# Dividing the second head's softmax weights on ScalarE instead of VectorE in a hybrid decoder trunk

## What was changed

The second head of a pair (h = 2p + 1) is no longer divided by VectorE. ScalarE multiplies each row by the reciprocal with the scale operand of two copies, in the same place of memory, and gives the same semaphore (p_ready). In ScalarE's list this stands behind the probT copy of the pair before, and ahead of the fqT and fkT copies (step 3), begin_sum (steps 1 and 3), the weight split (steps 0, 2, 4, 5) and yT_hi. The reciprocal itself stays on VectorE.

```diff
@@ block.scalar, mixer
+                def normalise_second(p):
+                    h = 2 * p + 1
+                    eng.wait_ge(rden_done, count(rden_done, l, h + 1))
+                    for t, cols in enumerate((slice(0, P), slice(P, CAUSAL))):
+                        e = eng.activation(prob[:, h % 4, cols], prob[:, h % 4, cols], ACT.Copy,
+                                           scale=rden[:, 1, t:t + 1])
+                    e.then_inc(p_ready, 1)
+
@@
                     if lagged:
                         probs_out(SLOTS[s - 1][1], 1)
+                    if kind == "pair":
+                        normalise_second(p)
                     for i in range(2 if s == FQ_STEP else 0):
@@ block.vector, mixer
                         normalise(l, 2 * p)
                         taps(l, step_taps[2])
                         inverse(l, 2 * p + 1)
-                        normalise(l, 2 * p + 1)
```

## The computation

```python
for l in range(DEPTH):                                   # DEPTH = 2
    h = layer_norm(ALPHA * h + 0.5 * swiglu_ffn(h, ...), ...)
    h = layer_norm(ALPHA * h + hybrid_mixer(h, ...), ...)
    h = layer_norm(ALPHA * h + 0.5 * swiglu_ffn(h, ...), ...)

# hybrid_mixer
proj = x @ w_in                                          # split into conv, forgetting, dilated parts
y = concatenate([conv_module(...), forgetting_attention(...), dilated_attention(...)], axis=-1)
return y @ w_o

# one head of attention, in substance
p = exp(s - max(s)); p = p / sum(p); o = p @ v
```

## Baseline

| | before |
|---|---|
| time, median of 3 runs | 968.86 us |
| the profiled execution's own time | 969.25 us |
| its span in the trace | 967.3 us |
| TensorE (PE) busy | 956.5 us, 99% |
| VectorE (DVE) busy | 659.3 us, 68% |
| ScalarE (ACT) busy | 508.1 us, 53% |
| GpSimd (POOL) busy | 37.0 us, 4% |
| chain that ended last | PE 98%, DVE 1%, DMA 1% |
| mean granted TensorE clock | 0.999 |

### One profiled run, no edit

The page is one execution under the profiler, slowest core; times in us unless marked ns, Lnnn a source line. Parts: engine busy times, 40 slices in busy tenths (PEclk is TensorE's granted clock), DMA queues, the critical chain, the costliest instruction groups (busy, mean ns, idle before and its releaser), DMA issues.

```text
span 967.3 us, 14780 instructions
## 1 busy us (share of the span) xinstructions
PE 956.5 (99%) x5295; PEld 813.7 (84%) x5295; DVE 659.3 (68%) x954; ACT 508.1 (53%) x688; POOL 37.0 (4%) x43
## 2 busy tenths in 40 slices
PE   8999999999999999999999999999999999999997
PEld 5888888889877888888888888888988788888886
DVE  5665655689998565655676565567999876565555
ACT  5554545455674545545455554544557655554541
POOL 0000000011002000000010000002000010000000
PEclk9999999999999999999999999999999999999999
DMA  9756556567325756557555655565763355655551
GB/s 307 248 175 213 178 189 236 193 219 220 132 88 159 233 173 198 192 177 239 170 196 174 210 180 185 199 224 177 240 210 115 122 194 178 195 194 177 194 195 43
DMA packets 124642, 182.32 MB, mean 188 GB/s; under 512 B 6080, under 2 KB 98368, under 8 KB 123840
## 3 DMA queue, kind: packets, MB, share of 16 engines
q1 hardware_dynamic: 123552, 178.91, 56.3%
q0 software_dynamic: 912, 2.88, 1.1%
q10 hardware_dynamic: 144, 0.07, 0.0%
HBM read 178.69 MB, written 1.05 MB: 186 GB/s over the span
## 4 chain that ended last, share of the span: by engine, by line
PE 98%; DVE 1%; DMA 1%; SPq 0%; issue 0%; ACT 0%; DVEq 0%
PE bank L537 30%; PE bank L541 16%; PE ybank L503 10%; PE ybank L509 10%; PE ybank L507 10%; PE bank L476 2%; PE ybank L746 2%; PE ybank L750 2%; PE ybank L751 2%; PE bank L479 2%; PE bank L483 2%; PE bank L430 2%; PE bank L665 1%; PE bank L733 1%; PE ybank L476 1%; PE ybank L479 1%
## 5 line engine op out<-in xcount | busy, mean ns | idle before, releaser
L1108 DVE TENSOR_TENSOR w_lo<-raw,w_hi 128x2048 fp32r<-128x2048 f32 (+1 forms) x155 | 355.1, 2291 | 238.0 <-ACT w_hi L884 238.0
L537 PE MATMUL bank<-xT,w_hi 128*128 128x512 f32 x1280 | 446.3, 392 | 0.0
L884 ACT ACTIVATE w_hi<-raw 128x2048 fp32r<-128x2048 f32 x160 | 305.7, 1911 | 258.0 <-PE bank L541 112.1
L541 PE MATMUL bank<-xT,w_lo 128*128 128x256 f32 x1280 | 359.5, 281 | 0.0
L537 PEld LDWEIGHTS bank<-xT,w_hi 128*128 128x128 f32 x1280 | 240.3, 188 | 52.6
L541 PEld LDWEIGHTS bank<-xT,w_lo 128*128 128x128 f32 x1280 | 240.8, 188 | 1.6
L503 PE MATMUL ybank<-w_hi,yT_hi 128*128 128x512 f32 x416 | 165.9, 399 | 0.3
L509 PE MATMUL ybank<-w_hi,yT_lo 128*128 128x512 f32 x416 | 162.8, 391 | 0.0
L507 PE MATMUL ybank<-w_lo,yT_hi 128*128 128x512 f32 x416 | 162.0, 389 | 0.0
L503 PEld LDWEIGHTS ybank<-w_hi,yT_hi 128*128 128x128 f32 x416 | 78.2, 188 | 18.2 <-issue 2.6
L509 PEld LDWEIGHTS ybank<-w_hi,yT_lo 128*128 128x128 f32 x416 | 77.9, 187 | 18.4
(11 more groups left out here) (127 smaller groups left out, 855.3 us busy)
## 6 DMA issues: line engine op xcount, KB each, us to landing
raw<-in_ffn_in SPq DMA_DIRECT2D x172, 512.0 KB, 4.7
raw<-in_ffn_out SPq DMA_DIRECT2D x88, 512.0 KB, 3.9
raw<-in_w_in SPq DMA_DIRECT2D x40, 512.0 KB, 4.5
raw<-in_w_o SPq DMA_DIRECT2D x16, 512.0 KB, 4.1
gb<-in_ln_gb SPq DMA_DIRECT2D x6, 1024.0 KB, 7.1
raw<-in_w_in SPq DMA_DIRECT2D x4, 520.0 KB, 6.3
raw<-in_ffn_in SPq DMA_DIRECT2D x8, 256.0 KB, 6.0
qk_swap<-qk_raw POOLq DMA_DIRECT2D x16, 128.0 KB, 3.0
```

Source lines behind the costliest of these rows:

```text
L537: m = eng.matmul(dst[:, :], wh[:, k, g, cols], xT[:, kk, :, :].rearrange("p a n -> p (a n)"), start=kk == 0, stop=False, skip_group_check= ...
L541: m = eng.matmul(dst[:, SEQ:2 * SEQ], wl[:, k, g, cols], xT_hi[:, kk, :], start=False, stop=kk == KT - 1, skip_group_check=True)
L884: eng.activation(w_hi[:, s, 0:width], raw[:, s, 0:width], ACT.Copy).then_inc(hi_done, 1)
L1108: eng.tensor_tensor(w_lo[:, s, 0:width], raw[:, s, 0:width], w_hi[:, s, 0:width].bitcast(F32), ALU.subtract).then_inc(lo_done, 1)
```

## Forecast, written ahead of the run

The prediction took waits between ScalarE and VectorE in the attention steps to hold up TensorE, which is full behind them. Two layers with 9.3 us each make 18.6 us: 968.9 + 18.6 = 987.5 us, between 979 and 992.

## On the chip

Run time went up by 1.9%.

The kernel with the change takes 987.17 us (median of 5 runs, 985.87 to 988.38), the kernel before 968.96 us (5 runs, 968.77 to 970.0). The ratio is 1.0186, with a 95% interval of 1.0175 to 1.0197: 18.2 us slower.

The account below looks back on a forecast made before the run.

Parts of the forecast that it names:

- a ring closed by order, not by work: Attention steps: reciprocal, ScalarE's copies, split, yT_hi, then VectorE's yT_lo, masks, split or taps, division and next reciprocal wait in turn.
- The length of a turn: One attention step around ScalarE and VectorE: 7 to 8.5 us, against some 5.5 us before the change.
- The terms that I listed: Per step: copies 0.7, weight split 1.8, yT_hi 0.4, yT_lo through masks 1.44, VectorE's split 2.2 or taps 0.8 to 2.4, division and reciprocals 0.9 us.
- The copies: ScalarE's two added copies, ahead of the split and yT_hi: an estimated 0.7 us.
- The shifts on TensorE: On TensorE: first output product 3.1 us later, forget-gate scores 5, second output unit 6.8, last transposes 9 to 10.
- 9.3 us a layer: Loss expected in each of two layers, making 18.6 us on top of 968.9 us.
- nothing would be regained behind the mixer: Behind the attention steps TensorE is full, so none of the delay is made up there.
- The way out that I named: ScalarE meets the reciprocal already done in most steps, products have more slack: time stays at 969 us; chance of same 0.04.

## Review

### Why the prediction was right, and where two of its terms were off

**The main cause was right: a ring closed by order, not by work.** The change put a wait for VectorE's second reciprocal into ScalarE's list ahead of a weight split of 1.9 us and of yT_hi, with which VectorE's next step begins. So each turn ran from the reciprocal through ScalarE's copies, split and yT_hi to VectorE's yT_lo, masks, split or conv taps, and the next reciprocal, and TensorE waited for what came out of it. With the same copies and the same wait moved behind yT_hi the kernel took 970.28 us, 1.0 us above before, against 18.2 us for the change. With only the wait in the place of the change, and no copies, it took 980.14 us, 10.9 us above before; with copies of the same size there and no wait, 973.02 us, 3.8 us above. Together, in one ring, they cost more than the 14.7 us of the two alone. The Trainium skill, "TensorE: Matmul & The Clock Gate", section "Architectural detail: the array is 16× 32×32, not 1× 128×128", says that ScalarE's and VectorE's queues are strictly first in, first out; this trace agrees: ScalarE stood idle for 12.2 us in all at the new wait, with a split behind it in four of six steps, and with copies and wait behind yT_hi the same split started at 263.62, straight behind its last copy of transposed weights (probT), in place of 265.94.

**The length of a turn was about right, though its sum was not.** I had said that a step would take 7 to 8.5 us in place of some 5.5. From yT_hi to yT_hi the changed kernel took 6.78, 6.70, 7.62 and 8.20 us in the first mixer (starts at 260.96, 267.74, 274.44, 282.06 and 290.26), the kernel before 5.64, 5.13, 6.16 and 5.75 us. The terms that I listed (copies 0.7, ScalarE's split 1.8, yT_hi 0.4, yT_lo and masks 1.44, VectorE's split 2.2 or taps 0.8 to 2.4, division and reciprocals 0.9) add up to 6.0 to 7.6 us, not to 7 to 8.5. With a split on both engines they give 7.4, and that turn took 7.40 us (reciprocals at 265.05 and 272.45): the terms were sound, and the range written down for them was up to 1 us too long. The longest turn, 8.20 us, has VectorE's split and taps together, which my sum took as one or the other.

**The copies were right.** I put them at 0.7 us a pair; the distance from their start to the split's is 0.70 to 0.71 us. The Trainium skill, "VectorE: DVE Perf Modes", section on the TRN2 errata, gives ScalarE 224 cycles and one per element for a source in SBUF; for 128 and 256 elements that is an estimate of 0.69 us at its 1.2 GHz, and the trace agrees.

**The shifts on TensorE were each put too high.** Forecast and measured in the first mixer: the first output product 3.1 and 2.6 us, the forget-gate scores 5 and 4.4 us, the second output unit 6.8 and 5.4 us, the last transposes before the conv norm 9 to 10 and 7.7 us. The step that failed is how far the ring had fallen behind at each place. The turns written down up to 1 us too long fit that, but the prediction doesn't show how it came to each shift, so which term of them was off stays open.

**The clock was left out.** The forecast had no term for TensorE's clock. In the changed kernel the granted clock fell to half, 1.2 GHz, behind some of the new idle stretches; a product of 512 columns then comes every 0.43 us in place of 0.23. In the first mixer nothing hid the second fall: the shift against the kernel before grew from 7.9 us at the conv transposes (292.01 against 284.43, with the records' start 0.33 us earlier) to 9.2 us at the mixer's end. With zeros multiplied in TensorE's waits, and nothing else changed, the clock stayed up, the kernel took 984.77 us, 2.4 us less, and each mixer lost 7.8 us against before.

**That the sum came out so closely was luck: two errors cancelled.** I forecast 9.3 us a layer, all of it waits, and so 987.5 us; 9.20 and 9.07 us a layer and 987.17 us were measured, of which 7.8 us a layer are waits and 1.2 to 1.4 the clock. Without the clock's loss the forecast would have been 2.7 us too high. That nothing would be regained behind the mixer was right: of the 424 us between the mixers TensorE is busy for 423.95 us in the kernel before and 423.96 us in the changed one.

**The way out that I named didn't happen.** The time would have stayed at 969 us if ScalarE had met the reciprocal already done in most steps and the output products had had slack. ScalarE stood idle for the reciprocal in 11 of 12 steps, and the first output product, which before started 0.10 us behind the end of its yT_lo, had no slack to give.

### What to carry to other kernels

Before work moves to an idle engine, look at what stands behind it in that engine's list: a wait put ahead of work that others need delays all of it, even where the moved work is short. Put such work behind the last thing that others wait for; here this took the loss from 18.2 to 1.0 us with the same instructions. ScalarE's 53% of busy time against VectorE's 68% said nothing of this: what counted was the slack behind each place in its list.

### What the runs showed of the hardware

A wait can cost TensorE more than itself: 5.7 us of longer matmuls came beside 12.2 us of idle time. (The 5.7 us are busy time of TensorE, 962.2 against 956.5 us, for the same instructions.) But equal idle stretches didn't act alike. In the changed kernel the first mixer's of 1.80 and 2.10 us were each followed by some 3 us at half the clock; in the second mixer, stretches of 1.80 and 2.08 us were followed by none, and one of 1.74 us was. In the kernel with only the wait, stretches of 1.0 to 1.1 us left the clock up and those of 1.40 and 1.43 us brought it down. In the kernels with the work behind the split and with the copies alone, whose waits were of 0.8 us at most, it stayed up all through the attention steps. Nor did one program keep to one clock: over five executions of the changed kernel the mean granted clock was 0.992 to 0.997, with 988.38 us at the lowest and 985.87 us at the highest. How much of the lost clock reached the end depended on where it fell: 2.4 us of the 5.7.
